# Attention loop on eight cores: two fill parts and one VectorE operation change places

## What was changed

On TensorE, fill part 0 moves ahead of `pe_comp` and fill part 2 ahead of the even `pe_av`. On VectorE, `dve_u` moves ahead of `dve_ae`. The repeated line `t = v_taken(n - 1)` gives the value it had.

```diff
--- before.py
+++ after.py
@@ -447,9 +447,9 @@
         e.wait_ge(v_f, N0 - 2)
         pe_qk(e, 0, 0)
         for n in range(NT + 2):
+            pe_fill(e, n, 0)
             if n >= 2:
                 pe_comp(e, n - 2)
-            pe_fill(e, n, 0)
             if n < NT:
                 pe_qk(e, n, 1)
             pe_fill(e, n, 1)
@@ -462,9 +462,9 @@
                 pe_av(e, n - 2, 1)
             if n + 1 < NT:
                 pe_qk(e, n + 1, 0)
+            pe_fill(e, n, 2)
             if n >= 2:
                 pe_av(e, n - 2, 0)
-            pe_fill(e, n, 2)
 
         for k in range(NO, 16):
             pe_out1(e, k, 0, 8)
@@ -961,10 +961,11 @@
             t = v_taken(n - 1)
             if t is not None:
                 dve_vo(e, t)
+            if n < NT:
+                dve_u(e, n)
             if 2 <= n < NT + 2:
                 dve_ae(e, n - 2)
-            if n < NT:
-                dve_u(e, n)
+            t = v_taken(n - 1)
             if t is not None:
                 dve_take(e, t)
             k = n - 1 - (NC_ - 1) * NS - O0
```

## The computation

```python
logits = einsum('bhtd,bhsd->bhts', q, k) * 64**-0.5
log_keep = where(mask, log_sigmoid(-logits), 0)        # mask: s < t
later = cumsum(log_keep, reverse=True) - log_keep      # over the keys s
log_a = log_sigmoid(logits) + later
a = where(mask, exp(log_a), 0)
o = einsum('bhts,bhsd->bhtd', a, v)
x = x + (o * silu(z)) @ b_w_out
x = x + (p @ ple_w) * sigmoid(x @ ple_gate_w)
```

## Baseline

| | us |
|---|---|
| median of 3 runs | 1195.21 |
| lowest, highest | 1193.18, 1267.72 |
| profiled execution, span of the slowest core (4) | 1194.8 |
| spans of the eight cores | 1185.9 to 1194.8 |
| PE busy | 1054.0 (88%) |
| DVE busy | 939.5 (79%) |
| ACT busy | 872.9 (73%) |
| POOL busy | 179.5 (15%) |

### Profiler output for the unedited kernel

How to read it: one execution, slowest core, us unless ns; L and a number is a source line. 1 busy time by engine, 2 the same in 40 slices (tenths; PEclk the granted TensorE clock), 3 DMA queues, 4 the chain that set the end, 5 groups by cost and what they waited for, 6 DMA issues and landing times.

```text
span 1194.8 us, 21855 instructions; the slowest of 8 cores (1185.9 to 1194.8 us)
## 1 busy us (share of the span) xinstructions
PE 1054.0 (88%) x5781; PEld 439.3 (37%) x5888; DVE 939.5 (79%) x1212; ACT 872.9 (73%) x1211; POOL 179.5 (15%) x224
## 2 busy tenths in 40 slices
PE   4879999998989988889889889889889887999997
PEld 1324434443444323333333333333333332333443
DVE  3666877433559999999999999999999999896332
ACT  2343322357659999999999999999999998895222
POOL 2004555376400000000000000000000000002335
PEclk9989999999989999999999999999999998899999
DMA  8996666741000010000000000000000006301223
GB/s 158 206 241 155 157 158 154 176 109 18 1 28 1 19 27 10 2 20 18 1 19 18 2 19 10 10 18 10 10 19 10 2 1 106 63 1 45 75 76 115
DMA packets 67334, 68.36 MB, mean 57 GB/s; under 512 B 38672, under 2 KB 55056, under 8 KB 66320
## 3 DMA queue, kind: packets, MB, share of 16 engines
q1 hardware_dynamic: 63040, 44.06, 14.1%
q0 software_dynamic: 3744, 22.55, 10.1%
q10 hardware_dynamic: 432, 0.35, 0.1%
HBM read 66.41 MB, written 16.78 MB: 70 GB/s over the span
## 4 chain that ended last, share of the span: by engine, by line
PE 56%; ACT 18%; issue 13%; DVE 7%; DMA 4%; POOL 1%; ACTq 1%; DVEq 0%; another core or an unknown queue 0%; SPq 0%; POOLq 0%
PE ps L552 8%; ACT E L872 8%; PE ps L506 8%; PE ps L581 7%; PE ps L630 6%; PE ps L647 5%; PE ps L672 5%; ACT spb L883 3%; PE ps L532 3%; PE ps L616 3%; PE ps L634 3%; DMA Win<-a_w_in 3%; ACT lnv L857 2%; PE ps L549 2%; PE ps L577 2%
## 5 line engine op out<-in xcount | busy, mean ns | idle before, releaser
L872 ACT ACTIVATE E<-ps 128x1024 f32<-128x1024 f32 (+1 forms) x320 | 307.2, 960 | 24.6 <-PE ps L634 19.3
L1114 DVE SCALAR_TENSOR_TENSOR E<-E,U 128x1024 f32<-128x1024 f32 (+1 forms) x160 | 178.6, 1116 | 17.4 <-ACT E L872 4.9
L883 ACT ACTIVATE spb<-E 128x1024 bf16<-128x1024 f32 (+1 forms) x160 | 159.9, 999 | 6.5 <-DVE E L1114 5.8
L630 PE MATMUL ps<-QT,KT 64*128 64x512 bf16 (+1 forms) x640 | 119.9, 366 | 47.7 <-ACT E L872 40.9
L506 PE MATMUL ps<-xh,Win 128*128 128x512 bf16 x502 | 121.7, 395 | 13.5 <-DVE xh L988 9.4
L672 PE MATMUL ps<-ab,Vt 128*64 128x512 bf16 (+1 forms) x704 | 124.3, 365 | 1.0 <-DVE ab L1130 0.7
L647 PE MATMUL ps<-spb,cstb 128*128 128x256 bf16 (+1 forms) x377 | 87.5, 326 | 29.8 <-ACT spb L883 20.3
L1108 DVE TENSOR_SCALAR U<-E 128x1024 f32<-128x1024 f32 (+1 forms) x160 | 101.3, 633 | 2.8 <-ACT E L872 2.8
L366 POOL DMA_DIRECT2D xh<-b_w_out x1 | 0.6, 570 | 676.0 <-PE ps L581 676.0
L389 POOL TENSOR_SCALAR wsb<-wst,vecs_sb 128x256 bf16<-128x256 f32 x128 | 79.8, 627 | 138.9 <-DMA wst<-w_kv 102.8
L1124 DVE SCALAR_TENSOR_TENSOR ab<-E,gb_y 128x1024 bf16<-128x1024 f32 x67 | 82.0, 1224 | 9.1 <-ACT gb_y L898 6.0
(11 more groups left out here) (102 smaller groups left out, 1741.2 us busy)
## 6 DMA issues: line engine op xcount, KB each, us to landing
wst<-w_kv SPq DMA_DIRECT2D x64, 128.0 KB, 3.7
wst<-b_w_in SPq DMA_DIRECT2D x64, 128.0 KB, 3.2
outT<-xT_sb SPq DMA_DIRECT2D x32, 256.0 KB, 2.5
xT_sb<-xT POOLq DMA_DIRECT2D x3, 2048.0 KB, 53.7
Win<-a_w_in POOLq DMA_DIRECT2D x8, 512.0 KB, 20.2
xT_sb<-xT SPq DMA_DIRECT2D x4, 512.0 KB, 9.9
Wout<-a_w_out POOLq DMA_DIRECT2D x1, 2048.0 KB, 47.4
Wgate<-ple_gate_w POOLq DMA_DIRECT2D x1, 2048.0 KB, 76.2
```

The lines of the kernel that those rows point to most:

```text
L630: ins = e.matmul(ps[:, h, lo:TT], KT2[c % 2][p0:p0 + 64, sk * 256 + par:sk * 256 + 256:2], QT2[c % 2][p0:p0 + 64, qt * TT + lo:(qt + 1) * ...
L872: e.activation(out=dst[:, :, lo:TT], in_=ps[:, 0:2, lo:TT], func=AF.Exp).then_inc(a_e, 1)
L883: e.activation(out=spb[n % 2][:, :, lo:TT], in_=E1[n % 2][:, :, lo:TT], func=AF.Ln).then_inc(a_sp, 1)
L1114: e.scalar_tensor_tensor(E1[n % 2][:, :, lo:TT], E1[n % 2][:, :, lo:TT], 1.0, U0[:, :, lo:TT], ALU.add, ALU.mult).then_inc(v_p, 1)
```

## Timing with the edit

The edit hardly moved the run time (-0.34%).

| | before | after |
|---|---|---|
| median, us | 1195.21 | 1190.65 |
| lowest of the runs, us | 1193.05 | 1189.13 |
| ratio, 95% interval | 1 | 0.9966 [0.9952, 0.998] |
| spans of the eight cores, us | 1185.9 to 1194.8 | 1184.0 to 1188.1 |

One run on each side was slow (1267.72 us before; 1255.40 after, with the cores of one die at granted clocks of 0.87 to 0.90 against 0.99), and ratios, differences and all further medians leave such runs out, which makes the medians here 1194.20 and 1190.27 us. The kernel is 0.34% faster, about 4 us, where 12 us were forecast. The difference is small but clear of the measurement's uncertainty.

What follows compares the result with a forecast made beforehand. No engine is free in the attention loop, and ScalarE's 6.3 us left in 150 caps the gain. From 1195 us, 10 for VectorE's gap and 2 for TensorE come off: 1183 us, range 1170 to 1198.

Steps and rivals of the forecast that it cites:

- The gap between 1+e and the product that reads it: VectorE, attention loop: neighbours start 0.80 us apart against 0.60 with an operation between, so 0.20 us a step goes away.
- the 26 us of VectorE's time: VectorE's queue over the loop: about 132 of 160 steps lose 0.20 us each, 26 us before ScalarE takes any back.
- ScalarE's share: Attention loop: ScalarE takes back much of VectorE's 26 us, in key, query or gate steps; two fifths, 10 us, counted.
- the ceiling: Attention loop, about 640 us: ScalarE has 6.3 us left in 150, so it can shrink about 4%, 27 us.
- the swap: TensorE: fill ahead serves the complement's 0.43 us waits, but odd scores wait 0.56 us more, mostly swapping one for another.
- the 2 us: TensorE: the gain counted from its new order, 2 us of the kernel's time.
- The even value product: TensorE: it waits for even weights coming 0.6 us later; the fill part of 0.5 to 0.8 us moved ahead covers that.
- The way to the slower side: VectorE stalls at 1+e, even weights come late: 0.1 us a step, 16 us, about 1205 us; over 2% slower: 0.04.

## Review

### Why the prediction had the direction and the mechanism, and gave three times the gain

**The main cause.** Moving 1+e ahead of the even weights took about 3.1 us off VectorE's queue in each round of 20 steps (one pair of heads), but the round became only 0.62 us shorter (91.43 to 90.81), because ScalarE is nearly as full as VectorE (144 us of 150 each) and holds the steps in which it also makes the passes of a key, query or gate projection. In 545 us of the loop before, ScalarE was idle 23.9 us on core 2, 18.3 of them waiting for TensorE and only 1.1, by the profile's list, waiting for VectorE's product. With the passes cut to an eighth of their columns, ScalarE waited 25.2 us for the product in the old order, and the same reorder was worth 17.0 us in place of 4, and 2.25 us a round in place of 0.62.

**The gap between 1+e and the product that reads it: right.** The forecast read 0.20 us from starts 0.80 us apart for neighbours against 0.60 with another operation between. In the trace after, the operation behind 1+e starts 0.60 us after it. Over the loop the gap was 3.06 us in a round with 16 such neighbours, 0.19 us each, so the 26 us of VectorE's time were sized right as well (8 x 3.06 = 24).

The Trainium skill, in "VectorE: DVE Perf Modes", section "The DRAIN you can't avoid", reports that eight copies took 13.88 us both with a semaphore after each and with one after the last only, so that the semaphore costs nothing extra there. That fits this trace for semaphores that are only set: every operation of VectorE in this loop sets one, and the even weights and the product start 1.14 us apart for a duration of 1.22. A product that waits for the operation just ahead of it starts 0.19 us later than one with another operation between, and the gain came from placing an independent operation between the two.

**ScalarE's share: the step that failed.** The forecast said that ScalarE takes back much of the 26 us and counted two fifths, 10 us, as kept. About one fifth was kept: 0.62 of 3.06 us a round. In the trace 1.62 us a round came back before the odd weights, whose waits for exp(-sums) grew from 6.6 to 16.6 us over about six rounds, and 0.91 before the product. The steps of a round show it; from the start of one product to the next, us, medians of core 2 over the six steady rounds, some of the 20 steps:

| step, projection in it | before | after |
|---|---|---|
| 0, keys | 4.59 | 4.78 |
| 2, values (second half) | 4.23 | 4.62 |
| 3, keys | 3.73 | 3.53 |
| 4, keys | 5.05 | 5.15 |
| 5, keys | 4.91 | 4.75 |
| 7, values (second half) | 4.21 | 4.21 |
| 12, values (second half) | 4.15 | 4.30 |
| 14, gate | 5.02 | 5.14 |
| 15, gate | 5.20 | 5.21 |
| 18, gate | 4.20 | 4.00 |
| 19, gate | 4.54 | 4.35 |

Steps 3, 5, 18 and 19 each gain 0.16 to 0.20 us. Steps 2, 7 and 12 have none to gain, as the end of the value projection already stood between 1+e and the product. In steps 4 and 14, behind short ones, and in step 0, behind the two that gained, VectorE arrives early, waits for ScalarE, and gives back 0.10 to 0.19. The largest loss, 0.39 us in step 2, and the 0.15 in step 12 fall where ScalarE isn't full: before, it was busy only 3.55 of 4.24 us in one such step 2 (635.29 to 639.53 us). After the change VectorE waits 0.39 us in step 2 for an exp(-sums) that ScalarE could start only after waiting 0.50 us for TensorE's sums. So part of the gain went to waits between the three engines and not to ScalarE's load alone. The forecast also took the loop for 640 us long; from its first 1+e to its last it is 727, which changes the ceiling from 27 to 30 us and nothing else. The 6 us in 150 that ScalarE had free set that ceiling; they didn't say that most of this free time was spent waiting for TensorE, which a shorter queue of VectorE doesn't end. Counting the time in which ScalarE waited for VectorE, instead of guessing one fraction, would have been the better term. The Trainium skill says in "Perfetto Trace Analysis", section "Optimization Strategy", that a kernel can have several regimes with a different most-contended engine in each. The trace before agrees, with regimes one or two steps long: on core 2, in a step with queries (671.26 to 676.31 us) ScalarE was busy all 5.05 us and VectorE 4.85, in a step with values (681.22 to 685.37 us) VectorE all 4.15 us and ScalarE 3.46.

**TensorE's fill parts: the swap was right, the 2 us were not.** The forecast expected a fill part (a piece of a projection's matmuls) ahead of the complement (the rest of a block's sums) to swap one wait for another. So it did: the 2.1 us before the complement went away and the odd scores waited 2.5 us more for the exponential. It still counted 2 us for TensorE. The two fill parts moved alone gave a ratio of 0.9999 [0.9989, 1.0009].

**The even value product: right, and worth more than the forecast gave it.** The forecast said in one sentence that the fill part moved ahead covers the even weights' coming 0.6 us later. Without it the change is a loss: 1+e moved alone took 1196.44 us against 1193.68, ratio 1.0025, because TensorE stood 5.6 us in 22 places before the even value product and the last third of a projection behind it reached ScalarE late. With 1+e and that one fill part moved, the ratio was 0.9973, as with the whole change (0.9966, intervals overlapping); with only the other one ahead, 1.0038.

**The way to the slower side.** The forecast had 1+e stalling VectorE while its exponential is late. That isn't seen: VectorE waited 2.8 us before 1+e in the whole kernel before and 2.9 after, on the page of each. The real risk was the other half of that sentence, the late even weights, and it had been covered by the fill part. Its sum is off as well: 0.1 us in each of 160 steps is 16 us, and 1195 and 16 are 1211 us, not 1205.

### What to carry to other kernels

In a loop where two engines are about equally full, price a gain on one of them step by step: it is kept only where the other one was waiting for the first, and idle time that it spends waiting for a third engine doesn't count. When an operation is put ahead of another on one engine, look for who reads the delayed one: in an in-order queue the wait there also delays independent work behind it, and putting that work ahead of the wait can turn a loss (1.0025) into a gain (0.9973). A reorder worth nothing alone may be what another one needs, so such pairs have to be tried together.

### What the runs showed of the hardware

A VectorE operation over 128x1024 elements that reads what the operation just ahead of it wrote started 0.80 us after it, where an independent one started 0.60 us after. From the even weights the product starts 1.14 us on, less than their duration of 1.22, so here neighbours without such a dependence overlap by 0.08 us. Cutting ScalarE's passes from 512 to 64 columns took its busy time from 87 to 77 us a round (521.10 and 470.44 us of 545, times rounds of 91.43 and 88.90), yet made the kernel only 1.5% faster in the old order, where VectorE was then busy 98% of the stretch.
